# The opening of a decoder trunk: x loaded in four pieces ahead of the weights, row tiles first, dt as a row tile

### What does this kernel compute?

```python
zxbcdt = h @ w_in
z = zxbcdt[..., :D_INNER]
xbc = zxbcdt[..., D_INNER:D_INNER + CONV_DIM]
dt_raw = zxbcdt[..., D_INNER + CONV_DIM:]
xbc = lax.conv_general_dilated(xbc, conv_w[:, None, :], ..., feature_group_count=CONV_DIM)
xbc = jax.nn.silu(xbc + conv_b)
dt = jax.nn.softplus(dt_raw + dt_bias)
```

### What was edited?

Four pieces of 512 columns of x are now loaded by the SyncE queue, two ahead of the first weight chunk and two behind it; the identity comes first on its own, the other constants after the fourth weight chunk. The small vectors move to the GpSimd queue. PE transposes the first half of x, starts the first row tile, and transposes the other half inside it; the small vectors are transposed after it. The dt columns are the upper half of an ordinary row tile of 128 columns, third in the first group (two chunks instead of one). Its sum is transposed back to tokens, and softplus, the sums over dt and the decays follow later in the group. The first group has functions of its own on every engine; the other groups keep theirs.

```diff
@@ -288,8 +291,10 @@
         rows = CH // n * P
         return w[bass.ds(r, rows), bass.ds(c, n)].rearrange("(k p) n -> p k n", p=P)
 
-    def group_chunks(g):
+    def group_chunks(g, first=False):
         cols = [COL_B + g * DS, COL_C + g * DS] + [COL_XS + g * GW + i * P for i in range(4)]
+        if first:
+            cols.insert(2, COL_DT - NHD)
         for c in cols:
             for r in range(2):
                 yield t["w_in"], r * CH, c, P
...
@@ -331,12 +336,28 @@
                 for k, args in enumerate(group_chunks(g)):
                     load(*args, also_next=(k == 11), wait=(k != 12))
 
+            def load_x(g):
+                cols = slice(g * BLK, (g + 1) * BLK)
+                e.dma_start(xin[:, :, cols], t["x"][0, :, cols].rearrange("(h p) n -> p h n", p=P)).then_inc(
+                    x_in[g], C.up(x_in[g]))
+
+            def load_first_group():
+
+                e.dma_start(ident[:, :], t["consts"][:, K_ID:K_ID + P]).then_inc(ident_in, C.up(ident_in))
+                load_x(0)
+                load_x(1)
+                for k, args in enumerate(group_chunks(0, first=True)):
+                    load(*args)
+                    if k == 0:
+                        load_x(2)
+                        load_x(3)
+                    if k == RAW - 1:
+                        e.dma_start(kst[:, K_TRI:], t["consts"][:, K_TRI:]).then_inc(consts_in, C.up(consts_in))
+
             C.n[w_split] = 1 - RAW
-            e.dma_start(kst[:, :], t["consts"]).then_inc(consts_in, 16)
-            load(t["w_in"], 0, COL_DT, NHD)
-            for g in range(2):
-                before = dict(C.n)
-                load_group(g)
+            load_first_group()
+            before = dict(C.n)
+            load_group(1)
             with C.loop(3, before, 2) as i:
                 for b in range(2):
                     load_group(2 * i + 2 + b)
...
@@ -470,44 +493,36 @@
                 last.then_inc(full[b], C.up(full[b]))
 
 
-            e.wait_ge(consts_in, C.next(consts_in))
-            e.wait_ge(vectors_in, C.next(vectors_in, 6))
-            fill(0)
-            e.wait_ge(dve_step, C.next(dve_step))
-            for k in range(5):
...
+            def x_transposes(g):
+                e.wait_ge(x_in[g], C.next(x_in[g]))
                 for h in range(NH):
-                    transposes((2 + 2 * g + h) % 8, [xin[:, h, (4 * g + i) * P:(4 * g + i + 1) * P] for i in range(4)],
-                               counted=False)
-
-
-            s = chunk()
-            e.wait_ge(act_split, C.next(act_split, 2))
-            for h in range(NH):
-                fill(2 + h)
-            for kt in range(KT):
-                if kt % 4 == 0 and kt:
-                    e.wait_ge(act_split, C.next(act_split, 2))
-                for h in range(NH):
-                    tk = slice(h * P, (h + 1) * P)
-                    w = slice(kt * NHD, (kt + 1) * NHD)
-                    o = ps[:, 2 + h, 0:NHD]
-                    e.matmul(o, actA[:, kt, 0, tk], whi[:, s, w], start=(kt == 0), stop=False)
-                    e.matmul(o, actA[:, kt, 0, tk], wlo[:, s, w], start=False, stop=False)
-                    last = e.matmul(o, actA[:, kt, 1, tk], whi[:, s, w], start=False, stop=(kt == KT - 1))
-            last.then_inc(w_used, C.up(w_used))
+                    transposes(2 + (2 * g + h) % 6,
+                               [xin[:, h, (4 * g + i) * P:(4 * g + i + 1) * P] for i in range(4)], counted=False)
+
+            def vector_transposes():
+                e.wait_ge(vectors_in, C.next(vectors_in, 6))
+                fill(6)
+                for k in range(5):
+                    last = e.transpose(ps[:, 6, k * 48:(k + 1) * 48], vst[0:48, k, :], ident[0:48, 0:48])
+                last = e.transpose(ps[:, 6, 240:272], nst[0:32, :], ident[0:32, 0:32])
+                last.then_inc(full[6], C.up(full[6]))
+                fill(7)
+                for k in range(2):
+                    last = e.transpose(ps[:, 7, k * 64:(k + 1) * 64], gst[0:64, k, :], ident[0:64, 0:64])
+                last.then_inc(full[7], C.up(full[7]))
+
+            e.wait_ge(ident_in, C.next(ident_in))
+            x_transposes(0)
+            x_transposes(1)
+
+            def dt_transposes():
+                e.wait_ge(dt_summed, C.next(dt_summed))
+                transposes(5, [dth[:, 1, c * P:(c + 1) * P] for c in range(NH)])
...
+            def first_group():
+
+                row_tile(0, actA, ready={0: 2, 4: 2, 8: 2, 12: 2},
+                         inside={2: lambda: x_transposes(2), 5: lambda: x_transposes(3)})
+                C.n[xT_ready] += 6
+                vector_transposes()
+                row_tile(1, actA)
+                row_tile(4, actA)
+                row_tile(0, actA)
+                dt_transposes()
+                row_tile(1, actA)
+                row_tile(0, actA)
+                dt_sums()
+                row_tile(1, actA)
+                column_block(2, actA, after={3: [cs_transposes]})
+
+            def group(par, prev):
+
+                pieces = {0: lambda: s1(prev), 1: s2, 2: s3, 3: s4, 4: lambda: s5(prev)}
                 for i in range(6):
                     row_tile(i % 2, actA)
...
-
-
-            step()
-            e.wait_ge(nab_ready, C.next(nab_ready))
-            e.activation(dv[:, 2, :], dv[:, 1, :], ACT.Exp).then_inc(uexp_ready, C.up(uexp_ready))
+
+            x_hi(0)
+            x_hi(1)
+            split_weights()
+            x_hi(2)
+            x_hi(3)
+            for _ in range(LEAD - 1):
+                split_weights()
+            C.n[full[6]] += 1
...
+            def first_group():
+                step()
                 step()
                 step()
                 cross(0)
-                if first:
-                    dt_decays()
+                constants_out()
                 step()
                 tanh(0)
-                if ssd:
-                    a1()
                 step()
                 cross(1)
-                if ssd:
-                    decay(0)
                 step()
                 tanh(1)
                 step()
+                dt_cross()
+                step()
+                step()
                 cross(2)
-                if ssd:
-                    decay(1)
                 step()
                 tanh(2)
-                if first:
-                    dt_cs2()
+                dt_exp()
                 step()
                 cross(3)
-                if ssd:
-                    a4()
                 step()
                 tanh(3)
                 step()
...
+            e.memset(xpad[:, :, 0:3], 0.0)
+            x_lo(0)
+            x_lo(1)
+            split_weights()
+            x_lo(2)
+            x_lo(3)
+            for _ in range(LEAD - 1):
+                split_weights()
...
+            def dt_add():
+                e.wait_ge(cross_out, C.next(cross_out))
+                e.tensor_tensor(dth[:, 1, :], ps[:, 4, 0:T], dth[:, 0, :], ALU.add).then_inc(free[4], C.up(free[4]))
+                e.wait_ge(free[4], C.now(free[4]))
+                e.memset(small[:, 95:96], 0.0).then_inc(dt_summed, C.up(dt_summed))
...
+            def first_group():
+
+                step()
+                step()
+                vectors_out()
+                e.wait_ge(free[7], C.now(free[7]))
+                e.tensor_copy(cwg[:, 0, :], cw[:, 0:30]).then_inc(dve_step, C.up(dve_step))
+                e.wait_ge(dve_step, C.now(dve_step))
+                step()
+                conv(0, 0)
+                step()
+                rotations_out()
+                step()
+                silu(0, 0)
+                step()
+                conv(1, 0)
+                step()
+                step()
+                dt_add()
+                step()
+                silu(1, 0)
+                conv(2, 0)
+                step()
+                softplus()
+                step()
+                silu(2, 0)
+                conv(3, 0)
+                step()
+                step()
+                silu(3, 0)
+                conv(4, 0)
+                step()
+                dt_sums()
+                step()
+                silu(4, 0)
+                conv(5, 0)
+                for _ in range(7):
+                    step()
+
+            def group(g, par):
...
+            for dst, src in ((vst[0:48, 0:4, :], t["conv_w"][0].rearrange("k (t p) -> t k p", p=P)),
+                             (vst[0:48, 4, :], t["conv_b"][0].rearrange("(t p) -> t p", p=P)),
+                             (nst[0:32, :], t["norm_w"][0].rearrange("(t p) -> t p", p=P)),
+                             (gst[0:64, 0, :], t["ln_g"].rearrange("a b (t p) -> (a b t) p", p=P)),
+                             (gst[0:64, 1, :], t["ln_b"].rearrange("a b (t p) -> (a b t) p", p=P)),
+                             (sink[:, :], t["sinks"].broadcast_to([P, 32]))):
+                e.dma_start(dst, src).then_inc(vectors_in, C.up(vectors_in))
```

(243 more changed lines are left out.)

70 lines of the change are left out of this document (16 added, 54 removed).

### Where does the old version spend its time?

One profiled execution on the slowest core, in us unless ns is written; L12 is line 12 of the kernel. 1 busy time (PEld: TensorE's weight loads), 2 busy tenths in 40 slices (PEclk: granted clock), 3 DMA queues, 4 the chain that ended last, 5 costly groups with the idle time before them and its releaser, 6 DMA issues.

```text
span 2567.5 us, 34206 instructions
## 1 busy us (share of the span) xinstructions
PE 2483.1 (97%) x12600; PEld 2105.2 (82%) x12600; DVE 1609.8 (63%) x2179; ACT 1122.1 (44%) x1560; POOL 36.5 (1%) x66
## 2 busy tenths in 40 slices
PE   6999999999999999999999999888999999999998
PEld 6888888888878888888888877777788888888886
DVE  5777777776558556556556585544685565565655
ACT  3444444444435434445444353443454443443442
POOL 0000000000000000000000000000000000000000
PEclk8999999999999999999999999998999999999999
DMA  6655555544647666566565453233475655655653
GB/s 177 177 160 160 160 160 155 155 151 169 212 152 218 226 190 188 192 190 191 191 190 188 169 177 134 82 106 126 138 232 197 189 187 195 184 190 194 188 189 115
DMA packets 498568, 445.78 MB, mean 174 GB/s; under 512 B 16112, under 2 KB 376960, under 8 KB 496896
## 3 DMA queue, kind: packets, MB, share of 16 engines
q1 hardware_dynamic: 495648, 430.98, 53.6%
q0 software_dynamic: 1440, 10.49, 1.1%
q10 hardware_dynamic: 1344, 2.42, 0.3%
HBM read 441.74 MB, written 2.10 MB: 173 GB/s over the span
## 4 chain that ended last, share of the span: by engine, by line
PE 91%; DVE 5%; ACT 2%; issue 2%; DMA 1%; POOL 0%; DVEq 0%; SPq 0%; ACTq 0%; POOLq 0%
PE ps L400 25%; PE ps L416 15%; PE ps L418 15%; PE ps L417 15%; PE ps L402 12%; PE ps L469 2%; DVE wlo L1131 1%; PE ps L448 1%; PE ps L450 1%; PE ps L449 1%; PE ps L561 1%; ACT whi L762 1%; DMA raw<-in_a_w_in 1%; PE ps L690 1%; PE ps L670 1%
## 5 line engine op out<-in xcount | busy, mean ns | idle before, releaser
L1131 DVE TENSOR_TENSOR wlo<-raw,whi 128x1024 fp32r<-128x1024 f32 x817 | 995.8, 1224 | 628.4 <-ACT whi L762 619.1
L762 ACT ACTIVATE whi<-raw 128x1024 fp32r<-128x1024 f32 x817 | 860.8, 1057 | 781.4 <-PE ps L418 521.1
L400 PE MATMUL ps<-actA,whi 128*128 128x512 f32 x2816 | 1000.7, 400 | 2.7 <-issue 1.1
L402 PE MATMUL ps<-actA,wlo 128*128 128x256 f32 x2816 | 790.3, 281 | 0.0
L400 PEld LDWEIGHTS ps<-actA,whi 128*128 128x128 f32 x2816 | 531.3, 189 | 132.4 <-issue 3.6
L402 PEld LDWEIGHTS ps<-actA,wlo 128*128 128x128 f32 x2816 | 534.0, 190 | 2.1 <-issue 1.7
L416 PE MATMUL ps<-whi,actB 128*128 128x512 f32 x1056 | 412.6, 391 | 3.0 <-DVE actB L1143 3.0
L417 PE MATMUL ps<-wlo,actB 128*128 128x512 f32 x1056 | 412.3, 390 | 0.0
L418 PE MATMUL ps<-whi,actB 128*128 128x512 f32 x1056 | 412.0, 390 | 0.0
L416 PEld LDWEIGHTS ps<-whi,actB 128*128 128x128 f32 x1056 | 199.0, 188 | 45.1 <-DVE actB L1143 3.6
L418 PEld LDWEIGHTS ps<-whi,actB 128*128 128x128 f32 x1056 | 199.1, 188 | 41.5
(11 more groups left out here) (208 smaller groups left out, 1777.2 us busy)
## 6 DMA issues: line engine op xcount, KB each, us to landing
raw<-in_mlp_w SPq DMA_DIRECT2D x512, 512.0 KB, 4.0
raw<-in_a_w_in SPq DMA_DIRECT2D x161, 512.0 KB, 4.0
raw<-in_a_w_out SPq DMA_DIRECT2D x64, 512.0 KB, 4.0
raw<-in_b_w_q SPq DMA_DIRECT2D x32, 512.0 KB, 4.5
raw<-in_b_w_o SPq DMA_DIRECT2D x32, 512.0 KB, 4.0
raw<-in_kv_w SPq DMA_DIRECT2D x16, 512.0 KB, 3.5
gb<-in_ln_g POOLq DMA_DIRECT2D x4, 1024.0 KB, 6.6
gb<-in_ln_b POOLq DMA_DIRECT2D x4, 1024.0 KB, 9.8
```

The costliest lines, as they stand in the source:

```text
L400: e.matmul(ps[:, b, :].rearrange("p (a n) -> p a n", a=2), whi[:, s, w], act[:, kt, :, :], start=(kt == 0), stop=False)
L402: last = e.matmul(ps[:, b, T:2 * T], wlo[:, s, w], act[:, kt, 0, :], start=False, stop=(kt == KT - 1))
L762: e.activation(whi[:, s, :], raw[:, r, :], ACT.Copy).then_inc(w_hi_done, C.up(w_hi_done))
L1131: e.tensor_tensor(wlo[:, s, :], raw[:, r, :], whi[:, s, :].bitcast(F32), ALU.subtract).then_inc(w_split, C.up(w_split))
```

### How fast was the old version?

| | before |
|---|---|
| median of 3 runs | 2571.07 us (2570.95 to 2572.75) |
| profiled execution | 2569.48 us, span 2567.5 us |
| mean granted TensorE clock | 0.981 |
| PE busy | 2483.1 us, 97% |
| DVE (VectorE) busy | 1609.8 us, 63% |
| ACT (ScalarE) busy | 1122.1 us, 44% |
| lo part of a weight chunk, L1131 on DVE | 817 of 1224 ns |
| hi part of a weight chunk, L762 on ACT | 817 of 1057 ns |
| one 512 KB piece of a_w_in, issue to landing | 4.0 us |

### What was predicted before the run?

The path through the opening was taken to bound the kernel; 10.5 + 2.7 + 2 + 1.3 + 5.6 = 22.1, with about 2 for the clock 24, against 45.9 before: 22 us gained, 2549 us, range 2541 to 2557.

### Faster or slower?

Change in run time: -0.31%.

The median went from 2570.95 us (2569.45 to 2572.75, 7 runs) to 2562.72 us (2559.00 to 2565.79, 7 runs), a ratio of 0.9969 with a 95% interval of 0.9958 to 0.9979: 8.2 us faster, where 22 were forecast. The profiled execution has a span of 2558.7 us, 8.8 less than before.

The account below looks back on a forecast made before the run.

Parts of the forecast that it names:

- at a load near 80%: In the new opening, VectorE gets softplus (6 us) among its weight splits, which may cost 1 to 2 us.
- The first row tile at about 10.5 us: Opening: loads in by about 7.5 us, then four hi and lo parts and one weight chunk, partly overlapped; start about 10.5.
- The work inside the first row tile: 16 transposes of x (2.7 us) and about 2 us waiting for the second chunk, queued behind the last parts of x.
- 2 had been set aside for the clock: Opening: about 2 us more if the clock falls in the gaps, bringing the equivalent start from 22.1 to 24.
- The dt tile at 5.6 us and the small transposes at 1.3: First group: the dt tile adds 5.6 us and the small transposes 1.3 us to the equivalent start.
- Nothing changes behind the opening: After the opening, TensorE is busy nearly all the time, so bringing row tiles forward shortens the run one for one.
- The sum: Equivalent full-clock start of the row tiles moves from 45.9 to 24 us; a gain of 22 us, to 2549.
- The other side: Opening gaps bring the clock to 0.5, stalls hold it through seven tiles: 29 us, about 2578; slower given 0.02.

### Why was the prediction wrong?

The forecast was 2549 us, 22 us faster; measured were 2562.7, 8.2 us faster. The direction was right, and so was the lever (the row tiles start 31.6 us earlier); the size was not. "The second group" below is the start of that group's first transposes of xT: at 109.0 us before, at 96.8 after.

**The main cause.** The row tiles were brought forward, but VectorE could not follow. In the row-tile stage VectorE takes 5.34 us for each row tile (two weight splits, a convolution, a silu, and 0.3 us of waiting for ScalarE) and TensorE 5.65, so VectorE catches up by 0.3 us per tile. The first group has work of its own for VectorE: some 2 us for the small vectors, 6 us for softplus, 1.4 us for the addition of the dt tile's halves and the sums over dt. Before, TensorE was held for 15 us by the product for dt while VectorE idled for 12.1 of them and weight chunks stood ready, and the softplus ran beside the first row tile; TensorE waited 0.6 us for VectorE in the first group. After, all of it falls between 31 and 71 us, where VectorE is busy 36.35 of 40 us (24.40 before). With the single large wait (6.3 us, for the sum for dt) taken away and nothing else changed, the kernel took 2562.05 us, no less (0.9969 of the kernel before, as with the wait): three other waits, 4.7 us in all, came, and VectorE's schedule moved by 0.3 us. With thirteen operations of the softplus chain (4.7 us of VectorE) left out as well, it took 2554.07 us (0.9932, interval 0.9909 to 0.9954; on another chip, where the kernel before took 2574.93) and the second group began 6.7 us earlier; with two taps fewer in six convolutions too, 2553.99 us (0.9927), and TensorE was busy 40.00 of 40 us. From the end of the first row tile to the second group it then took 63.5 us instead of 72.4. The 8.9 us between them are what TensorE's waits for VectorE, and the clock that falls in them, cost the new opening.

**The step that failed.** The prediction put softplus among VectorE's splits "at a load near 80%", said that this may cost 1 to 2 us, and left even that out of its sum, which has no term for TensorE waiting for VectorE once the second row tile runs. 80% fits the mean over a whole later group (51.4 of 66.65 us, 77%, in the kernel before), with its column block, where VectorE has little but the splits. In the stage to which softplus was moved VectorE already takes 5.34 of TensorE's 5.65 us for a tile's ordinary work, 94%. The term was mis-sized: 1 to 2 us against 8.9.

**The first row tile at about 10.5 us.** It started at 12.54. The first x piece let the transposes start at 5.81, and they and the first pairs ran at half clock (16 transposes 3.73 us; pairs 0.64 us apart). The forecast had counted the loads, four hi and lo parts and one weight chunk up to there, but had no term for these transposes.

**The work inside the first row tile.** 2.7 us for transposes of x and 2 us of waiting beside the 5.6 of the matmuls, 10.3 us in all, were forecast; the tile took 24.39 - 12.54 = 11.85. The wait for the second chunk was 1.9 us, as forecast; the rest is mostly the half clock of the first pairs and transposes. With the late start its end is 3.6 us behind the forecast of 20.8, of which 2 had been set aside for the clock.

**The dt tile at 5.6 us and the small transposes at 1.3.** Three row tiles took 17.1 us from 25.26, 5.7 each: right. The small transposes took 0.9 us.

**Nothing changes behind the opening.** The forecast said that what is gained there shortens the run one for one. In the profiled pair the lead was 12.3 us at the last transposes of y (607.1 us before, 594.8 after) and 8.8 at the end. In the eight profiled executions of all kernels the rest, with the same code, took between 1959.6 and 1963.9 us; the kernel before had 1960.4 and the kernel after 1963.9. So the 3.5 us of this pair lie within that scatter, though at its slow end. Behind that point the same 9416 matmuls kept TensorE busy 1898.8 us before and 1901.5 after, so 2.6 of the 3.5 us lie in TensorE's busy time and not in its waits; the mean granted clock of the records is 0.98 in both and doesn't tell them apart. The medians moved by 8.2 us where the second group moved by 12.2; whether a part of those 4 us belongs to the change, and what sets the scatter, stays open and was not tried.

**The sum.** A gain of 22 us would put the second group at 109.0 - 22 = 87.0 us. It came at 96.8: 1.6 us from the first row tile (3.6 less the 2 set aside), 8.6 from the wait of 6.3 us with eight pairs of matmuls at 0.64 instead of 0.35 us behind it, less 0.4 for the small transposes. These 9.8 us are the explained part of the 13.7 us by which the median missed the forecast; the other 4 are the open ones above.

**The other side.** A clock held at 0.5 through all seven tiles did not come about. Behind the slow first pairs (up to 16.7 us) it fell to 0.5 once, in the wait for the dt sum, and was back some 5.5 us after TensorE had started again. The Trainium skill, "TensorE: Matmul & The Clock Gate", Part 1, says that the low clock is the default and that activity releases it. The trace agrees: 0.50 from 48 to 52 us, 1.00 again from 56.

**Was the order of the queues a cause of its own?** Partly. With the copy and the addition for dt moved ahead of a tanh and two splits, the wait was 1.8 us instead of 6.3, and the stretch from the end of the first row tile to the second group took 68.3 us instead of 72.4 (2558.39 us; the interval of its ratio overlaps that of the kernel after). In that execution the first row tile ended 4.6 us later, so in absolute time the second group began 0.5 us later, and how much of the 4 us is the order alone isn't shown. With the first convolution moved ahead of three splits the sum for dt came no earlier (49.2 us against 48.2): the splits were later, and ScalarE waited 2.4 us for a load. A better order shares out VectorE's time; the run with less work for VectorE shows how much there is to share.

**Do the transfers of weights set the pace?** Up to 32 us they have a part: between 22 and 32 us ScalarE waited five times, 5.5 us in all, for weights, VectorE was busy 4.75 us of the 8 from 24 to 32, and the first convolution began 10.9 us after its tile. That is where VectorE's lag begins; no run has faster loads, so what they cost is open. From 31 to 71 us they aren't the limit: with less work for VectorE and the same loads TensorE was busy 40.00 of 40 us.

### What carries over to other kernels?

When TensorE's start is moved forward, add up for each helper engine what it must do per tile in that very stage and set it against TensorE's time per tile; a mean load over a longer stretch hides that there is no slack. Work that lay in an idle place before (here softplus beside a slow product) has to be paid for in the stage to which it moves. And a wait that stands out in a trace isn't yet a cost that can be taken back: see whether the engine behind it is idle or full before moving the wait.

### What did the hardware show that was not expected?

The granted clock in the records was 1.00 in every window up to 44 us of the kernel after, yet its first row pairs came 0.64 us apart until about 16.7 us and 0.35 us apart later:

```profile
13.10 0.41 PE L425 MATMUL ps<-actA,wlo 128*128 128x256 f32 x1
13.31 0.63 PE L423 MATMUL ps<-actA,whi 128*128 128x512 f32 x1
13.74 0.41 PE L425 MATMUL ps<-actA,wlo 128*128 128x256 f32 x1
...
18.61 0.40 PE L423 MATMUL ps<-actA,whi 128*128 128x512 f32 x1
18.85 0.28 PE L425 MATMUL ps<-actA,wlo 128*128 128x256 f32 x1
18.96 0.39 PE L423 MATMUL ps<-actA,whi 128*128 128x512 f32 x1
```

0.64 us is the distance of pairs that the windows at 0.50 show. So at the start of this execution the spacing of equal matmuls told the clock, and the record did not. It isn't so in every execution: with the first convolution moved ahead, the record had 0.56 from 12 to 16 us and 0.59 from 16 to 20, beside pairs 0.64 us apart. The Trainium skill's page "TensorE: Matmul & The Clock Gate", Part 1, warns that clock events in a trace have been observed to be unreliable; this trace agrees.
